# An encoder block on eight cores: three reorderings, of v's copies, of x1's transposes and of one product

**Trace summary.** The page is one execution under the profiler, slowest core; times in us unless marked ns, Lnnn a source line. Parts: engine busy times, 40 slices in busy tenths (PEclk is TensorE's granted clock), DMA queues, the critical chain, the costliest instruction groups (busy, mean ns, idle before and its releaser), DMA issues.

```text
span 670.2 us, 11113 instructions; the slowest of 8 cores (667.0 to 670.2 us)
## 1 busy us (share of the span) xinstructions
PE 586.2 (87%) x3100; PEld 266.3 (40%) x3100; DVE 340.2 (51%) x581; ACT 369.4 (55%) x611; POOL 253.6 (38%) x240
## 2 busy tenths in 40 slices
PE   2964985897888999999999988999999999999996
PEld 0321432443443444443444433444444444444443
DVE  0336549496754655454533314354544445555486
ACT  5284585775765777776754344434344444444464
POOL 2033135157435566565553243323323333322300
PEclk9987898998998999999999998999999999999999
DMA  8956300101900039510064172111210112121023
GB/s 187 164 154 172 100 0 2 64 1 18 171 4 2 1 62 164 154 64 1 1 105 85 33 156 65 64 63 65 79 63 21 45 63 79 64 95 48 16 105 116
DMA packets 13050, 48.84 MB, mean 73 GB/s; under 512 B 1840, under 2 KB 1984, under 8 KB 11456
## 3 DMA queue, kind: packets, MB, share of 16 engines
q0 software_dynamic: 3632, 17.38, 15.7%
q1 hardware_dynamic: 9360, 30.75, 14.1%
HBM read 57.11 MB, written 8.39 MB: 98 GB/s over the span
## 4 chain that ended last, share of the span: by engine, by line
PE 65%; ACT 11%; DVE 10%; issue 9%; POOL 2%; DMA 1%; DVEq 1%; ACTq 0%; SPq 0%; POOLq 0%
PE bank L1052 44%; PE bank L1070 15%; DVE cE L813 2%; ACT x1T L717 2%; DVE hT L777 2%; ACT L539 2%; DMA xT<-xT 1%; DVE vb L830 1%; ACT hT L485 1%; PE bank L1127 1%; DVE Gst L860 1%; PE bank L1322 1%; ACT lf L541 1%; PE bank L1133 1%; ACT lf L514 1%
## 5 line engine op out<-in xcount | busy, mean ns | idle before, releaser
L304 POOL TENSOR_TENSOR lf<-cE 128x512 f32<-128x512 f32 x24 | 25.1, 1046 | 134.7 <-DVE cE L813 134.7
L369 POOL TENSOR_TENSOR ypT<-ta,tb 128x512 bf16<-128x512 f32 x32 | 40.6, 1268 | 82.4 <-DVE tb L937 82.4
L1052 PE MATMUL bank<-Wg,x1T 128*128 128x512 bf16 x256 | 57.7, 379 | 6.4 <-ACT x1T L717 6.4
L1052 PE MATMUL bank<-hT,Wza 128*128 128x512 bf16 x256 | 61.9, 386 | 0.2 <-issue 0.2
L1052 PE MATMUL bank<-Wout,ypT 128*128 128x512 bf16 x256 | 58.0, 379 | 3.6 <-POOL ypT L369 3.6
L1052 PE MATMUL bank<-hT,Wzb 128*128 128x512 bf16 x256 | 60.8, 380 | 0.0
L934 DVE TENSOR_TENSOR ta<-ta,bank 128x512 f32<-128x512 f32 x32 | 22.0, 687 | 72.8 <-PE bank L1052 72.8
L813 DVE TENSOR_TENSOR_SCAN cE<-mask01s,lf 128x512 f32<-128x512 f32 x24 | 30.9, 1288 | 48.5 <-ACT lf L514 34.9
L1070 PE MATMUL bank<-hT,WAq 128*128 128x512 bf16 x128 | 38.4, 428 | 12.3 <-DVE hT L777 11.4
L837 DVE COPY kt<-bank 128x512 bf16<-128x512 bf16 (+1 forms) x31 | 11.0, 353 | 65.5 <-PE bank L1098 65.5
L451 POOL TENSOR_TENSOR sty<-sty,nhalf 128x1 f32<-128x1 f32 x16 | 8.8, 550 | 89.8 <-DVE sty L967 89.8
(11 more groups left out here) (141 smaller groups left out, 1259.0 us busy)
## 6 DMA issues: line engine op xcount, KB each, us to landing
xT<-xT SPq DMA_DIRECT2D x16, 512.0 KB, 6.8
xC<-x SPq DMA_DIRECT2D x16, 512.0 KB, 4.1
out<-yo SPq DMA_DIRECT2D x12, 512.0 KB, 2.9
stage<-w_ab SPq DMA_DIRECT2D x8, 512.0 KB, 4.2
Wza<-w_z POOLq DMA_DIRECT2D x2, 1024.0 KB, 17.2
Wzb<-w_z POOLq DMA_DIRECT2D x2, 1024.0 KB, 23.3
Wout<-w_out POOLq DMA_DIRECT2D x2, 1024.0 KB, 13.6
Wg<-w_g POOLq DMA_DIRECT2D x2, 1024.0 KB, 18.4
```

Source lines behind the costliest of these rows:

```text
L304: pool.tensor_tensor(out=lf[e].rearrange("p (t i) -> p t i", t=4), in0=c4, in1=c4[:, :, 63:64].to_broadcast([128, 4, 128]), op=ALU.subtrac ...
L369: pool.tensor_tensor(out=ypT[s % 2][:, fb, :], in0=ta[n % 2], in1=tb[n % 2], op=ALU.add).then_inc(g_yp, 1)
L1052: ins = pe.matmul(out, lhsT=l, rhs=r, start=(i == 0), stop=(i == n - 1))
```

**Timings so far.**

| what | value |
|---|---|
| time, median of 3 runs | 671.59 us (671.58 to 671.86) |
| time of the profiled execution | 671.8 us |
| its span | 670.2 us on the slowest core, 667.0 on the fastest |
| PE busy | 586.2 us, 87% |
| ACT busy | 369.4 us, 55% |
| DVE busy | 340.2 us, 51% |
| POOL busy | 253.6 us, 38% |
| DMA | 48.84 MB, mean 73 GB/s |

**Reference program.**

```
def reference(x, p, w_in, ...):
    h = rms_norm(x, norm_pre)
    qA, fA, iA, gA, qB, kB, vB, gB, aB, zA, zB = jnp.split(h @ w_in, ...)
    forget = lb + (1.0 - lb) * jax.nn.sigmoid(fA)
    # branch A: k = 1 - forget, q = silu(qA), v = iA; branch B: low-rank gate
    o_a = gated_linear_attention_chunked(q_a, 1.0 - forget, iA, log(forget))
    o_a = head_rms_norm(o_a, head_norm_a, H_A) * jax.nn.silu(gA)
    log_alpha = jax.nn.log_sigmoid(aB @ w_gla_up + b_gla) / GLA_TAU
    o_b = gated_linear_attention_chunked(qB * (DK_B ** -0.5), kB, vB, log_alpha)
    o_b = head_rms_norm(o_b, head_norm_b, H_B) * jax.nn.silu(gB)
    y = jax.nn.sigmoid(zA) * (o_a @ w_branch_a) + jax.nn.sigmoid(zB) * (o_b @ w_branch_b)
    x = x + rms_norm(y @ w_out, norm_post)
    e = rms_norm(p @ w_ple, norm_ple)
    return x + jax.nn.sigmoid(x @ w_ple_gate) * e
```

**Patch.** On VectorE, in periods 0 to 13, v's copy of tile G0 moves ahead of the period's first scan, and that of tile G1 ahead of the first decayed key. On TensorE, unit 8's first product moves ahead of the first row tile's output projection, between the sums of tiles 30 and 31. The transposes of x1 of row tile t (from t = 1) move from the start of row period t+1 to unit 9+2t, between its third and fourth product. On ScalarE, the wait for the last tile of oT moves from the start of the row stage to the first cast of x1.

```diff
--- before.py
+++ after.py
@@ -696,6 +696,9 @@
                                    accum_out=ste[n % 2][:, hf:hf + 1]).then_inc(a_esq, 1)
 
             def cast_x1(t):
+                if t == 0:
+
+                    act.wait_ge(g_oT, 32)
                 act.wait_ge(g_x1, t + 1)
                 if t >= 1:
                     act.wait_ge(p_xtr, t)
@@ -728,8 +731,6 @@
                 row_gate(t, 0)
                 row_gate(t, 1)
 
-
-            act.wait_ge(g_oT, 32)
             ne = 0
             for t in range(12):
                 if t >= 1:
@@ -897,9 +898,8 @@
                 if p >= 0:
                     copy_kt(G0)
                     mask_scores(G0)
+                    copy_v(G0, bk[1])
                 scan(j0, 0)
-                if p >= 0:
-                    copy_v(G0, bk[1])
                 ends(j0, s, 2 * i if hh < 8 else i, 0)
                 if hh < 8:
                     scan(j0 + 1, 1)
@@ -916,11 +916,9 @@
                 if p >= 0:
                     copy_kt(G1)
                     mask_scores(G1)
+                    copy_v(G1, bk[1])
                 if hh < 8:
                     k_decayed(j0, s, 2 * i, 0)
-                if p >= 0:
-                    copy_v(G1, bk[1])
-                if hh < 8:
                     k_decayed(j0 + 1, s, 2 * i + 1, 1)
                 else:
                     k_decayed(j0, s, i, 0)
@@ -1228,7 +1226,19 @@
                 if p == -1:
                     x_sums(1)
 
-            def unit(n, after_v):
+            def x1_cols(t):
+                pe.wait_ge(a_x1b, t + 1)
+                if t >= 1:
+                    pe.wait_ge(a_x1T, t)
+                else:
+                    pe.wait_ge(a_rl, 32)
+                for k in range(8):
+                    ins = pe.transpose(out=bankb(7)[:, k * 128:(k + 1) * 128], in_=x1b[:, k * 128:(k + 1) * 128],
+                                       identity=ident)
+                ins.then_inc(p_xtr, 1)
+
+            def unit(n, after_v, cols=None, first=True, rest=True):
+
 
                 s, fb = divmod(n, 8)
                 bu = [unit_bank(n, q) for q in range(4)]
@@ -1236,17 +1246,20 @@
                 if n < 8:
                     pe.wait_ge(d_wza[fb // 4], 16)
                     pe.wait_ge(d_wzb[fb // 4], 16)
-                if n == 0:
-                    pe.wait_ge(a_g, 32)
-                    pe.wait_ge(g_wab, 8)
-                if n % 8 == 0:
-                    pe.wait_ge(g_oT, 16 + 4 * (s + 1))
-                if n >= 1:
-                    if after_v:
-                        pe.wait_ge(v_ya, n)
-                    else:
-                        pe.wait_ge(a_zb, n)
-                mm_acc(bankf(bu[0]), [(Wza[:, fb, k, :], hT[s][:, k, :]) for k in range(8)]).then_inc(p_za, 1)
+                if first:
+                    if n == 0:
+                        pe.wait_ge(a_g, 32)
+                        pe.wait_ge(g_wab, 8)
+                    if n % 8 == 0:
+                        pe.wait_ge(g_oT, 16 + 4 * (s + 1))
+                    if n >= 1:
+                        if after_v:
+                            pe.wait_ge(v_ya, n)
+                        else:
+                            pe.wait_ge(a_zb, n)
+                    mm_acc(bankf(bu[0]), [(Wza[:, fb, k, :], hT[s][:, k, :]) for k in range(8)]).then_inc(p_za, 1)
+                if not rest:
+                    return
                 if n >= 1:
                     if after_v:
                         pe.wait_ge(v_yb, n)
@@ -1258,6 +1271,8 @@
                 elif n >= 1:
                     pe.wait_ge(v_yb, n)
                 mm_acc(bankf(bu[2]), [(Wa[:, k, fc], oT[s][:, k, :]) for k in range(4)]).then_inc(p_oa, 1)
+                if cols is not None:
+                    x1_cols(cols)
                 pe.wait_ge(a_za, n + 1)
                 mm_acc(bankf(bu[3]), [(Wb[:, k, fc], oT[4 + s][:, k, :]) for k in range(4)]).then_inc(p_ob, 1)
 
@@ -1312,17 +1327,6 @@
                     mm_acc(bankf(5 + hf), [(pT[(t // 4) % 2][:, k, (t % 4) * 128:(t % 4 + 1) * 128],
                                             Wple[:, k, hf * 512:(hf + 1) * 512]) for k in range(2)]).then_inc(p_e, 1)
 
-            def x1_cols(t):
-                pe.wait_ge(a_x1b, t + 1)
-                if t >= 1:
-                    pe.wait_ge(a_x1T, t)
-                else:
-                    pe.wait_ge(a_rl, 32)
-                for k in range(8):
-                    ins = pe.transpose(out=bankb(7)[:, k * 128:(k + 1) * 128], in_=x1b[:, k * 128:(k + 1) * 128],
-                                       identity=ident)
-                ins.then_inc(p_xtr, 1)
-
             def gate_proj(t, before, halves=(0, 1)):
                 b0 = gate_banks(t)
                 pe.wait_ge(a_x1T, t + 1)
@@ -1342,22 +1346,22 @@
             pe.wait_ge(a_sq, 32)
             ne = 0
             for t in range(12):
-                if t >= 1:
-                    x1_cols(t - 1)
+                if t == 0:
+                    o_sums(30)
+                    unit(8, False, rest=False)
+                    o_sums(31)
+                else:
+                    if t == 1:
+                        x1_cols(0)
                     e_proj(t - 1, ne)
                     ne += 1
                     gate_proj(t - 1, (v_yn, 2 * (t - 1) + 1))
-                if t == 0:
-                    o_sums(30)
                 y_proj(t, (a_gt, 2 * (t - 1) + 1) if t >= 1 else None)
-                if t == 0:
-                    o_sums(31)
-                unit(8 + 2 * t, False)
+                unit(8 + 2 * t, False, first=t > 0)
                 if early_e(t) is not None:
                     e_proj(early_e(t), ne)
                     ne += 1
-                unit(9 + 2 * t, False)
-            x1_cols(11)
+                unit(9 + 2 * t, False, t if t >= 1 else None)
             e_proj(11, ne)
             ne += 1
```

**Effect.** New time over old: 0.9776, so faster.

The changed kernel takes 656.89 us (median of four runs, 654.83 to 657.63) against 671.67 us (671.58 to 671.86) for the kernel before. The ratio is 0.9776, 95% interval 0.9763 to 0.9788: faster by 14.8 us.

What follows compares the result with a forecast made beforehand. TensorE was taken to bound the kernel nearly everywhere the change acts. Gains of 4 + 7.5 + 5.5 + 5 = 22 us, less 2 us for new waits, gave 651.5 us, range 646.5 to 658.5 us.

Steps and rivals of the forecast that it cites:

- Second tile of the A periods: Branch A: v's copy ahead of the decayed key starts the next projections about 0.8 us earlier, five periods counted, 4 us.
- First copy in A ahead of the scan: Branch A, first tile: moving v's copy ahead of the scan gains nothing, since VectorE's chain of two scans sets the pace.
- B periods: Branch B, first tile: v's copy ahead of the scan removes TensorE's 1.04 us wait in eight periods, 7.5 us.
- The passage: Before the row stage: unit 8's first product fills TensorE's hole, 4 us, plus 1.5 to 2 if the clock holds: 5.5 us.
- Row periods: Row stage: a product behind the transposes hides ScalarE's x1T copy, a 0.51 us wait, in ten periods, 5 us.
- The 2 us taken off for waits that come up: Whole kernel: 2 us subtracted from the summed gain of 22 us for new waits in place of those removed.
- The way to the other side: Scans wait for TensorE's v product; 14 periods lose 1 us each, other gains 10 us: 675 us; chance of slower 0.04.

**Why the prediction was right in its range and wrong in its split.**

The forecast was 651.5 us, 20 us off the time, with 646.5 to 658.5 us as the range; the time is 656.89 us, 14.8 us off. The direction and the range held. The cause of the gain is two of the four moves: v's copy ahead of the scan in the eight branch B periods (with that alone put back the kernel took 662.64 us, 5.8 us more) and x1's transposes ahead of a period's last product (put back: 663.02 us, 6.1 us more). The earlier product of unit 8 gave 1.9 us (put back: 658.77 us; by the stretches about 3 us, since the passage took 17.6 us in the mean of five runs and 20.5 us without the move), and the moves of v's copies in branch A nothing (put back: 656.20 us). Together 13.8 of the 14.8 us; the rest is not assigned. That the time fell inside the range owes something to luck: a term of 4 us came to nothing and one of 5.5 us to 2 to 3 us, while the row periods gave 1 to 2 us more than forecast.

- **Second tile of the A periods, "the next period's projections start about 0.8 us earlier", 4 us: this step failed.** The A periods take 125.98 us, mean of eight cores, before 126.15 us. The prediction priced what the earlier copy saves TensorE at its outputs, and nothing for the two keys that it puts back on VectorE, though VectorE's later work sets TensorE's next waits. The two decayed keys, ahead of both of which the copy now stands, start behind GpSimd's decayed queries instead of ahead of them; the median key went from 1008 ns, with the copies in their old places, to 1636 ns, and VectorE's busy time in the stretch from 89.5 to 95.8 us. In the third A period, counted from the tile's v product, the outputs come 0.39 us earlier and VectorE's output gate 1.02 us later. So TensorE's waits ahead of the second tiles, which were to fall by 0.8 us in each of five periods, went from 18.2 to 18.9 us (core 1, copies back and changed kernel); only those of the first tiles fell, from 2.9 to 0.3 us. In all TensorE's idle time fell by 1.4 us, and the clock took that back: its busy time on the same work rose by 1.4 us. In the second A period TensorE waited 2.63 us instead of 2.13 us for ScalarE ahead of the eight products of a row sum, and these then took 3.44 us at a granted clock of 0.52 instead of 1.89 us at 1.00. The granted clock from 76 to 202 us on core 1 is 0.93 in the changed kernel, 0.96 before and 0.96 again with the A copies put back. With the queries made to wait for the keys, a key takes 678 ns and the idle time falls by a further 1.6 us, but the products take 5.1 us longer at a clock of 0.91, and the kernel is slower, 659.60 us. Why the clock falls further there stays open.
- **First copy in A ahead of the scan, "buys nothing there", because VectorE's two scans set the pace: right as far as both A moves together show.** It was not run alone. TensorE's waits for the first tiles did fall, by 2.7 us in six periods, but TensorE then stood longer ahead of the second tiles. The tiny copy of the chunk sums (cs) behind a scan ends with GpSimd's subtraction beside it, and takes 1.05 us; before the change v's copy filled a part of that time, and the copy of the sums took 0.72 us after the first of the two scans.
- **B periods, 7.5 us from a wait of 1.04 us in each of eight: the mechanism was right, the size too large by a fifth to a quarter (5.8 us by the times, 6.3 us by the stretches).** The waits for v fell from 8.1 us to 0.5 us (core 1), but new ones came, as in the fifth B period, where GpSimd's scaling of the branch weights, itself behind a transfer of these weights, ran against the scan (2.02 us instead of 1.22 us) and TensorE then waited 1.20 us for GpSimd's state. On four cores GpSimd stood 2.6 to 2.9 us for that transfer, TensorE then waited 0.6 to 1.2 us for GpSimd's state, and the B periods took 129.8 to 130.4 us; on the other four GpSimd stood 0.7 to 1.4 us, TensorE had no such wait, and the B periods took 128.9 to 129.0 us.
- **The passage, 5.5 us: the mechanism was right, and a new wait took about half or more (1.9 us by the times, about 3 us by the stretches).** The gate's wait fell from 2.44 us to 0.30 us and the half-rate products went back to 1.89 us, as forecast. But x's first row tile, issued beside the loads of the second half of the gate weights (Wg) and of p's tiles (pT), landed 14.3 to 15.4 us after its issue. Before, other work was long enough to hide it; now GpSimd stands idle for 5.34 us until it is there, and TensorE 3.10 us behind (core 1). Over 40 core traces with the same loads the passage follows the landing: tiles land after 11.1 to 15.7 us, the passage takes 14.7 to 19.9 us, with a correlation of 0.95. With these loads held back the tile lands in 6.1 to 7.6 us and the passage takes 16.49 us instead of 17.6 us in the mean of those traces; the kernel's 655.31 us is not clear of noise. The core with the earliest tile had no wait for it, and its 14.7 us are 5.8 us less than the 20.5 us of before: the forecast price, without the late tile.
- **Row periods, 5 us from an idle time of 0.51 us in each of ten: the mechanism was right, the term too small (6.1 us by the times, 7.2 us by the stretches, 0.72 us a period).** The idle time that the profile gives begins at the modelled end of the product before, while products in a row start ahead of that end (a gate product here every 0.22 us, each listed as 0.38 us long). From the embedding's product to the gate's product TensorE took 1.59 us before (451.18 to 452.77) and 0.87 us after (459.18 to 460.05): 0.72 us, where 0.56 us of idle time stood in the row before the gate's product.
- **The 2 us taken off for waits that come up: too small.** By the stretches the four terms of 4, 7.5, 5.5 and 5 us came to 0.2, 6.3, 1.8 and 7.2 us, 15.5 us instead of 22 us.
- **The way to the other side, scans that wait for TensorE's v product, 675 us: did not come.** In B the scan starts 0.17 us behind its input, as before. In the last A period it starts 0.35 us later than its input allows, since the copy is not over.

The Trainium skill, "SBUF — State Buffer", section "Who interferes with whom", says that VectorE and GpSimd share one pair of SBUF ports as an exclusive lock, which a VectorE operation with two SBUF inputs needs when GpSimd reads SBUF, and that the order of issue decides who blocks. The trace agrees: a key and a scan, with two SBUF inputs, take 0.68 and 1.2 us alone and up to 1.75 and 2.1 us behind a GpSimd operation, while v's copy, which reads PSUM, took 0.66 to 0.69 us in both kernels, with GpSimd busy or not.

**What to carry to other kernels.**

Moving one operation in front of two others on an engine also changes what its neighbour meets; before pricing such a move, look at what the engine that shares its path starts in the freed moment, and at whether the gain reaches the next operation of every engine or only TensorE's. When a hole in front of a stage is filled, list the transfers that the stage needs and when they land, since their landing is the next floor. Price a wait behind a row of products by the spacing of the starts and not by the idle time alone. Compare TensorE's busy time on the same work as well as its idle time: less waiting can come back as slower products.

**What the runs showed of the hardware.**

VectorE's busy time, read on the slowest core of each execution, grew by 10.9 us (340.2 to 351.1 us) with the same 581 instructions in another order; 6.3 us of it lie in the A stretch, and with the copies in A put back they go (89.5 us there, as before, instead of 95.8 us). The shortest example is a scan that starts 0.13 us behind a GpSimd operation of 1.05 us and takes 2.00 us, next to one of 1.21 us on the same data sizes; timeline of the changed kernel, first A period, core 1:

```profile
76.33 1.21 DVE L814 TENSOR_TENSOR_SCAN cE<-mask01s,lf 128x512 f32<-128x512 f32 x1
77.65 0.17 DVE L786 COPY cs<-cE 128x8 f32<-128x8 f32 x1
77.69 1.05 POOL L304 TENSOR_TENSOR lf<-cE 128x512 f32<-128x512 f32 x1 [15.17 <-DVE cE L814]
77.82 2.00 DVE L814 TENSOR_TENSOR_SCAN cE<-mask01s,lf 128x512 f32<-128x512 f32 x1
```

GpSimd ends at 78.74 us; from there to the scan's end (79.82 us) is 1.08 us, a little less than a scan alone: that fits an operation that stood still for most of GpSimd's and then ran at its own pace, rather than one that was slow throughout. The copy of 8 columns above takes 0.17 us here, where it started 0.04 us ahead of GpSimd, and 1.05 us where it starts behind.

A kernel can also get less steady by getting faster. Before, the passage took 20.5 us and the B periods 135.7 us on every core; in the changed kernel the passage takes 17.5 to 19.5 us, following the landing of x's first tile, and the B periods 128.9 to 130.4 us, depending on when the branch weights land. The times of the runs spread by 2.8 us instead of 0.28 us. With unit 8's product put back the passage is 20.51 us on every core again and the times still spread by 1.95 us, so the late tile alone does not make the spread.
